# The low weights of a token tile in one pass at its end instead of after each half chunk

## What was changed

The block of low matmuls leaves the walk over the K tiles and stands behind it. A token tile now takes the high matmuls of all its K tiles first and then the low ones, half 0 and half 1; with k = 8 that is 16 high, 8 low. The waits are the same four and still stand ahead of the first matmul that needs them. What is called at i == k - 3 stays tied to that K tile's high matmuls. `by_kind` and `in_parts` are as before, as is everything on the other engines.

```
                         nc.tensor.matmul(bank, lh, wh[:, i, :], start=first and i == 0, stop=False)
                         nc.tensor.matmul(bank, ll, wh[:, i, :], start=False, stop=False)
-                        if i in (k // 2 - 1, k - 1):
-                            half = i // (k // 2)
-                            if tok == 0 and not (fresh is not None and at.stage == 0):
-                                pe.wait_ge(lo_ready, 2 * chunk + half + 1)
-                            for i in range(half * (k // 2), (half + 1) * (k // 2)):
-                                mm = nc.tensor.matmul(bank, xh[:, k0 + i, tok * P:(tok + 1) * P], wl[:, i, :], start=False,
-                                                      stop=last and i == k - 1)
+                    for half in range(0 if mixed_ahead or by_parts else 2):
+                        if tok == 0 and not (fresh is not None and at.stage == 0):
+                            pe.wait_ge(lo_ready, 2 * chunk + half + 1)
+                        for i in range(half * (k // 2), (half + 1) * (k // 2)):
+                            mm = nc.tensor.matmul(bank, xh[:, k0 + i, tok * P:(tok + 1) * P], wl[:, i, :], start=False,
+                                                  stop=last and i == k - 1)
```

## What the kernel has to compute

```
def _swiglu(x, w_gate, w_up, w_down):
    return (jax.nn.silu(x @ w_gate) * (x @ w_up)) @ w_down
...
    hf = _swiglu(_rms_norm(x, g[0]), ffn_w_gate[layer, 0], ffn_w_up[layer, 0], ffn_w_down[layer, 0])
    x = x + 0.5 * _rms_norm(hf, g[1])
    xn = _rms_norm(x, g[2])
```

## Baseline

| | us |
|---|---|
| median of 3 runs (1534.61 to 1536.35) | 1535.64 |
| the profiled execution | 1535.95 |
| its span, first to last instruction | 1534.2 |
| VectorE busy | 998.4 |
| ScalarE busy | 811.1 |
| GpSimd busy | 366.9 |
| idle of all 1272 matmuls L953 with XH, just before them | 0.2 |

### Profiler output for the unedited kernel

How to read it: one execution, slowest core, us unless ns; L and a number is a source line. 1 busy time by engine, 2 the same in 40 slices (tenths; PEclk the granted TensorE clock), 3 DMA queues, 4 the chain that set the end, 5 groups by cost and what they waited for, 6 DMA issues and landing times.

```text
span 1534.2 us, 18898 instructions
## 1 busy us (share of the span) xinstructions
PE 1520.7 (99%) x7155; PEld 1247.1 (81%) x7155; DVE 998.4 (65%) x1218; ACT 811.1 (53%) x1072; POOL 366.9 (24%) x394
## 2 busy tenths in 40 slices
PE   9999999999999999999999999999999999999999
PEld 7788888788888888877878888887878888787887
DVE  5655566666655656466766656568976666897664
ACT  5544465564444544356765554456365445637542
POOL 2342020014420344111101342023650001365200
PEclk9999999999999999999999999999999999999999
DMA  9865764277557664565436765664654456475453
GB/s 306 250 212 172 250 209 145 64 238 226 177 195 257 196 221 157 200 234 179 169 133 199 224 211 172 231 229 145 218 179 165 165 199 241 155 226 155 165 177 125
DMA packets 261576, 298.13 MB, mean 194 GB/s; under 512 B 80469, under 2 KB 174853, under 8 KB 261504
## 3 DMA queue, kind: packets, MB, share of 16 engines
q1 hardware_dynamic: 258880, 289.11, 57.0%
q0 software_dynamic: 2480, 8.03, 1.6%
q10 hardware_dynamic: 144, 0.03, 0.0%
HBM read 278.24 MB, written 1.07 MB: 182 GB/s over the span
## 4 chain that ended last, share of the span: by engine, by line
PE 88%; DVE 5%; ACT 3%; issue 1%; DMA 1%; POOL 1%; SPq 1%; ACTq 0%; DVEq 0%; POOLq 0%
PE ACC L946 24%; PE ACC L953 24%; PE ACC L947 24%; PE ACC L874 1%; PE ACC L1147 1%; PE ACC L1149 1%; PE ACC L1148 1%; DVE WL L2599 1%; DVE YC L2611 1%; PE ACC L1244 1%; PE TB L971 1%; PE ZB L1111 1%; PE ACC L1031 1%; PE ACC L1030 1%; PE ACC L1246 1%
## 5 line engine op out<-in xcount | busy, mean ns | idle before, releaser
L2294 DVE TENSOR_TENSOR WL<-RAW,WH 128x2048 fp32r<-128x2048 f32 (+2 forms) x256 | 519.4, 2068 | 210.5 <-ACT WH L1538 209.6
L1538 ACT ACTIVATE WH<-RAW 128x2048 fp32r<-128x2048 f32 (+3 forms) x254 | 419.3, 1698 | 158.3 <-PE ACC L953 98.5
L946 PE MATMUL ACC<-WH,XH 128*128 128x512 f32 (+2 forms) x1272 | 491.2, 387 | 0.7 <-ACT WH L1538 0.4
L947 PE MATMUL ACC<-WH,XL 128*128 128x512 f32 (+2 forms) x1272 | 488.1, 385 | 0.0
L953 PE MATMUL ACC<-WL,XH 128*128 128x512 f32 (+2 forms) x1272 | 334.4, 385 | 0.2 <-DVE WL L2294 0.2
L946 PEld LDWEIGHTS ACC<-WH,XH 128*128 128x128 f32 x1272 | 238.9, 188 | 52.7 <-issue 3.0
L947 PEld LDWEIGHTS ACC<-WH,XL 128*128 128x128 f32 x1272 | 239.0, 188 | 46.2
L953 PEld LDWEIGHTS ACC<-WL,XH 128*128 128x128 f32 x1272 | 236.2, 188 | 47.9 <-DVE WL L2294 0.6
L2136 POOL COPY HID<-TURNED 128x512 uint16<-128x512 uint16 x88 | 111.4, 1310 | 167.2 <-DMA TURNED<-PLANES 167.2
L1642 ACT ACTIVATE SIDE<-ACC,RX 128x256 f32<-128x256 f32 x88 | 41.1, 473 | 204.3 <-PE ACC L953 204.3
L946 PE MATMUL ACC<-WH,HH 128*128 128x512 f32 x352 | 137.3, 390 | 0.0
(11 more groups left out here) (333 smaller groups left out, 1940.6 us busy)
## 6 DMA issues: line engine op xcount, KB each, us to landing
RAW<-w_in_in SPq DMA_DIRECT2D x66, 1024.0 KB, 6.3
RAW<-ffn_w_gate_in SPq DMA_DIRECT2D x42, 1024.0 KB, 5.1
RAW<-ffn_w_up_in SPq DMA_DIRECT2D x42, 1024.0 KB, 7.5
RAW<-ffn_w_down_in SPq DMA_DIRECT2D x32, 512.0 KB, 4.5
RAW<-ffn_w_down_in SPq DMA_DIRECT2D x16, 1024.0 KB, 7.0
RAW<-mlstm_w_in_in SPq DMA_DIRECT2D x16, 1024.0 KB, 7.2
RAW<-ffn_w_down_in SPq DMA_DIRECT2D x16, 768.0 KB, 6.0
RAW<-attn_w_in_in SPq DMA_DIRECT2D x12, 1024.0 KB, 7.1
```

The lines of the kernel that those rows point to most:

```text
L946: nc.tensor.matmul(bank, lh, wh[:, i, :], start=first and i == 0, stop=False)
L947: nc.tensor.matmul(bank, ll, wh[:, i, :], start=False, stop=False)
L1538: nc.scalar.activation(WH[:, slot, lo:hi], RAW[:, slot, lo:hi], ACT.Copy).then_inc(hi_ready, 1)
L2294: nc.vector.tensor_tensor(WL[:, slot, lo:hi], RAW[:, slot, lo:hi], WH[:, slot, lo:hi].bitcast(F32), ALU.subtract).then_inc(lo_ready, 1)
```

## On the chip

Slower: a run takes 0.51% more time than it did.

The change makes the kernel slower: 1541.97 us (median of 6 runs) against 1534.58 us (6 runs), a ratio of 1.0051 with a 95% interval of 1.0040 to 1.0061. That is 7.39 us more; the prediction was 7.41 us. The time forecast, 1543.4 us, lies 1.4 us above the measured one, because the sum was added to the profiled execution of before, 1535.95 us, and not to the median.

The account below looks back on a forecast made before the run. TensorE (PE), busy 99% of the span, was taken as the bound. Terms 3.63 + 3.63 + 0.13 + 0.02 = 7.41 us on the profiled 1535.95 us gave 1543.4 us, range 1540.5 to 1545.

Parts of the forecast that it names:

- The second high half: Wait for the second high weight half, met after 8 matmuls instead of 12; it still fits, cost 0.
- The fourth chunk: First stage: the stall moves from the first low weight half to the second, net +0.02 us.
- `tail`, 4 x 0.907 = 3.63 us: Last down product of four ffn stages: token tile 0's transposes come four matmuls earlier and wait 0.907 us longer each.
- The place at 674: The `tail` that already had a listed 0.8 us stall; expected to stall 1.74 us after the change.
- First products: Token tile 1's transposes in a stage's first product, four matmuls earlier: 4 x 0.907 = 3.63 us, plus a fifth place.
- the fifth: First to second mix2 layer: 0.84 us of margin against 0.907 and 0.06 of release, so 0.13 us.
- No gain from XL being ready earlier: Next stage's XL, ready earlier against its use, is worth nothing; second half said to be used after 12 matmuls.
- The clock: Granted clock was 1.00 around a 0.83 us stall, so the 1.74 us stall expected at 674 costs only its length.
- Rival four: Half clock for one token tile, 5.44 us, after each of eight stalls: 43.5 us lost, 1586.9 us; chance 0.02.
- Half of it: Token tile 1's X hangs on the earlier transposes, so its move costs nothing: 1539.6 us; chance 0.05.
- given back: Later stalls that hang on other engines shrink by the delay, at most some 5 us: 1538.4 us; chance 0.03.
- not slower: Low weights' slack removes the stall at 47.33, worth 0.51 us: 1535.4 us; chance 0.05, 0.02 of it faster.

Follow-up runs that it names:

- e3: Changed order, only token tile 1's transposes of X back after 14 matmuls, `tail` left after 10: 1537.37 us, ratio 1.0024 to the kernel before.
- e2: Changed order, only `tail`'s transposes back after 14 matmuls, token tile 1's left after 10: 1537.23 us, ratio 1.0025 to the kernel before.
- e7: Changed order, both sets of transposes of X moved to after 6 of 24 matmuls: 1549.93 us, ratio 1.0106 to the kernel before.
- e9: Changed order, both sets of transposes of X moved to after 2 of 24 matmuls: 1567.57 us, ratio 1.0225 to the kernel before.
- e1: Changed order, both sets of transposes of X back after 14 of 24 matmuls: 1533.22 us, ratio 1.0000 to the kernel before.

## Looking back

### Why the prediction was right, point by point

- **The second high half, 0.91 us earlier: nothing.** Right: the waits of the changed kernel have no further one for WH, only that of the fourth chunk.
- **The fourth chunk: the stall moves, net 0.02 us.** Right in place and kind. The stall stands before the second low half, 0.18 us idle, where 0.40 from start to start less the 0.16 that records overlap would be 0.24. (The 0.40 in the prediction is 49.98 - 49.64 = 0.34 and the 0.06 from a releaser's end to PE's start.)
- **`tail`, 4 x 0.907 = 3.63 us.** Right, and isolated: with only `tail` early, e3, the loss is 3.9 us. The place at 674 did not show the 1.7 us I gave it. That figure carried over the accident of the trace of before; with GpSimd on time the stall is 0.70. The price of the move is the same 0.9 either way, which is why the sum held.
- **First products, 4 x 0.907 and 0.13 at the fifth.** Right: e2 leaves 3.8 us. At the fifth, the margin of 0.84 was used up as expected; the last four transposes start 0.06 behind the add, and from the matmul before to the second behind them it takes 1.52 us against 1.34, 0.18 more.
- **No gain from XL being ready earlier.** Right, though with a slip: in the changed order XL's second half is used after 8 matmuls, not 12. XL was in time before at the first boundary, its first four about half a us ahead of the first matmul at 193.72, so there was no wait to win. In the changed kernel all eight are done at 193.28, before the first matmul at 193.61. The one wait for XL in either list, 0.2 us, is in the first stage at 16 to 17.
- **The clock.** The row of before, 1.00 after 0.83 us, held for all eight stalls of the profiled execution, up to 0.96 us at the fourth `tail`. The trace of before had longer stalls than that one: PE stood 1.13 us at 725 and 1.05 us at 1137 and 1404, the 1.1 of the earlier trace rows, and the granted clock stayed at 1.00. Rival four's price of 5.44 us a fall was too high by a factor of about three (e7: 1.6), but behind longer stalls it is no empty one, as e7 and e9 show. One of the six runs of the change, the slowest with 1544.33 us, has a mean clock of 0.999, as the slower pair of e7 has; that it paid one such fall fits but isn't shown, since that run has no profile.
- **The rivals.** Half of it falls by e2 and e3, given back by the full 7.4 us, not slower by the result itself; by e1 the slack of the low weights is worth nothing, to within the interval.
- **The closeness.** That 7.39 and 7.41 agree to 0.02 us is luck. The interval of the ratio reaches from 6.1 to 9.4 us, and the half of e3 came out at 3.9 us where the sum has 3.63.

What made the forecast possible was a reading that the waits list does not give. It had one stall of 0.8 us at the transposes. That seven others started 0.05 or 0.06 us behind the add that frees them, without being listed, was seen only by setting the end of the releaser against the start of the released in the timeline.

### What to carry to other kernels

When a loop is reordered, what hangs on a loop index moves along, counted in instructions of the engine's queue: count how many stand before each foreign call in both orders. A call that starts as close behind its releaser as these, 0.05 to 0.06 us, has no margin, though the list of waits may not show it. Each matmul by which it came earlier was lost in full at those eight places, as what stood behind it on the engine had to wait too; at the ninth, with 0.84 us of margin, four matmuls cost only 0.18. Here i == k - 1 instead of k - 3 would have kept the place and the time.

### What the runs showed of the hardware

To half clock after the stalls I had given a chance of 0.02, for stalls of 0.6 to 1.7 us. In the profiled executions the clock never fell behind a stall of up to 1.82 us; it fell once behind 2.07 us, in e7, and seven times of eight behind 2.42 to 2.55, in e9. What decides between falling and staying at one length is not settled; the one that stayed was the longest. The fall came after the stall had ended, up to 1.6 us later (at 688.89 in e9, behind the stall that ended at 687.29). Each fall halved the pace of the next matmuls, from 0.2267 to 0.42 us, and cost 1.3 to 2.0 us on top of the stall itself. The Trainium skill (TensorE: Matmul & The Clock Gate, HAM oscillation — how this bites in real kernels) says that waits between bursts of matmuls put PE back to half clock. The falls in e7 and e9 agree with it. The waits in its example are longer, about 3 to 5 us.
